# Scores and key transposes as one matmul, and the causal mask moved to VectorE

## The diff under test

One matmul per head multiplies the keys with a strided operand of two blocks, an identity that is copied ahead of `z` and the queries, so that its result holds token-major keys beside the scores, in banks 4 and 7. The mask product goes away. VectorE multiplies the scores with a 0/1 triangle into a new tile, and then multiplies that with the exponential, bounded by one. The token-major values go to bank 6, one step earlier, and the fillers are spread anew.

```diff
-M_FILL = ((2, 1, 1, 1), (2, 2, 1, 1), (2, 2, 1, 1), (2, 2, 1, 1), (2, 1, 0, 0))
+M_FILL = ((1, 1, 3), (2, 1, 3), (2, 1, 3), (2, 1, 3), (2, 1, 0))
...
+            nc.gpsimd.tensor_copy(z_all[:, 0:P], ident).then_inc(s_idc, 1)
...
                 def weighted_keys(p):
-                    act.wait_ge(s_tk, NP * l + p + 1)
+                    act.wait_ge(s_sw, NP * l + p + 1)
...
-                        ins = A(ktok[0:r, h], psum[0:r, 7, h * MD:(h + 1) * MD], ACT.Copy, scale=gT[0:r, p, 0, h:h + 1])
+                        keys_out = psum[0:r, (4, 7)[h // 2], h % 2 * 256:h % 2 * 256 + P]
+                        ins = A(ktok[0:r, h], keys_out, ACT.Copy, scale=gT[0:r, p, 0, h:h + 1])
...
                     dve.wait_ge(s_swp, NP * l + p + 1)
+                    if l or p:
+                        dve.wait_ge(s_sw, NP * l + p)
...
+                    for k in range(2):
+                        scores = psum[0:r, (4, 7)[k], :].rearrange("p (h b t) -> p h b t", h=2, b=2)[:, :, 1, 0:r]
+                        ins = V.tensor_tensor(causal[0:r, 2 * k:2 * k + 2, 0:r], scores, tri, ALU.mult)
...
-                    V.tensor_tensor(sw[0:r, :, 0:r], ch(4, p)[0:r], eexp[0:r, :, 0:r], ALU.mult).then_inc(s_sw, 1)
+                    V.scalar_tensor_tensor(sw[0:r, :, 0:r], eexp[0:r, :, 0:r], 1.0, causal[0:r, :, 0:r], ALU.min,
+                                           ALU.mult).then_inc(s_sw, 1)
...
                 def scores(p):
                     if p:
                         pe.wait_ge(s_st, NP * l + p)
+                        pe.wait_ge(s_hx, MH * (NP * l + p))
                     for h in range(MH):
-                        ins = M(psum[0:r, 4, head(p, h)], z[:, h, cs], z[:, 4 + h, cs], start=True, stop=True)
+                        at = P + (4 + h) * T + p * P
+                        ident_and_query = z_all[:, 0:2 * at].rearrange("p (b c) -> p b c", b=2)[:, :, 0:P]
+                        out = psum[0:r, (4, 7)[h // 2], h % 2 * 256:(h % 2 + 1) * 256].rearrange("p (b c) -> p b c", b=2)
+                        ins = M(out, z[:, h, cs], ident_and_query, start=True, stop=True)
...
-                    M(e5, rconst[:, R_ID:R_ID + P], wide(R_NEG, p), start=True, stop=False)
                     pe.wait_ge(s_bd, a + 1)
-                    M(e5, acl[:, p * P:(p + 1) * P], bd[:, a % 2, :, 0:r], start=False, stop=True).then_inc(s_e, 1)
+                    M(e5, acl[:, p * P:(p + 1) * P], bd[:, a % 2, :, 0:r], start=True, stop=True).then_inc(s_e, 1)
...
                     fill(l, "m", p, 0)
                     if p:
                         from_state(p)
+                    if p < NP - 1:
+                        if p:
+                            pe.wait_ge(s_ownc, (NP - 1) * l + p)
+                        else:
+                            pe.wait_ge(s_hx, MH * (a + 1))
+                        values(p + 1)
                     fill(l, "m", p, 1)
                     if p < NP - 1:
                         scores(p + 1)
-                        pe.wait_ge(s_hx, MH * (a + 1))
-                        token_major(p + 1, 8, s_tv)
                         exponents(p + 1)
                     fill(l, "m", p, 2)
-                    if p < NP - 1:
-                        pe.wait_ge(s_vev, a + 2)
-                        token_major(p + 1, 0, s_tk)
-                    fill(l, "m", p, 3)
```

More of the change, by code:

```diff
@@ L72 @@
 C_R = 1408
-R_ROW, R_NEG, R_ID = 0, 512, 1024
-R_COLS = 1152
+R_ROW, R_TRI = 0, 512
+R_COLS = 640
 R_BLOCK = 64 + 4
@@ L100, in constants @@
             r[base + h, R_ROW + h * P:R_ROW + (h + 1) * P] = 1.0
-        r[:, R_NEG + h * P:R_NEG + (h + 1) * P] = np.tril(np.full((P, P), -1e30, np.float32), -1)
-    r[:, R_ID:R_ID + P] = np.eye(P)
+    r[:, R_TRI:R_TRI + P] = np.triu(np.ones((P, P), np.float32))
     return c
@@ L150, in hymba_step @@
         qT = place("qT", [P, AJ, T], where=hh_off + upper)
-        z = place("z", [P, 4 * MH, T])
+        z_all = place("z", [P, P + 4 * MH * T])
+        z = z_all[:, P:].rearrange("p (n t) -> p n t", n=4 * MH)
         th = place("th", [P, 4, 4, HALF], F32R, where=top[0] - 4 * MH * T * 4)
@@ L174, in hymba_step @@
         bd = place("bd", [P, 2, MH, P], F32R)
+        causal = place("causal", [P, MH, P])
         ncr = place("ncr", [P, T], F32R)
@@ L269, in hymba_step @@
         s_aoh, s_ao = sem("s_aoh"), sem("s_ao")
-        s_tv, s_vev, s_tk, s_kev = sem("s_tv"), sem("s_vev"), sem("s_tk"), sem("s_kev")
+        s_tv, s_vev, s_kev = sem("s_tv"), sem("s_vev"), sem("s_kev")
         s_e, s_ex, s_swp, s_sw = sem("s_e"), sem("s_ex"), sem("s_swp"), sem("s_sw")
@@ L277, in hymba_step @@
         s_zclear = sem("s_zclear")
+        s_idc = sem("s_idc")
         s_ncr, s_bd = sem("s_ncr"), sem("s_bd")
@@ L506, in exponent_rows @@
                                             "p (h t) -> p h t", h=MH)[:, :, 0:r], ALU.mult).then_inc(s_bd, 1)
+            pool.wait_ge(s_const, 16)
+            nc.gpsimd.tensor_copy(z_all[:, 0:P], ident).then_inc(s_idc, 1)
             pool.wait_ge(s_rcon, 1)
@@ L710, in values @@
                     act.wait_ge(s_tv, NP * l + p + 1)
-                    A(vtok[0:r, :, 0:MD], psum[0:r, 7, :].rearrange("p (h d) -> p h d", h=MH), ACT.Copy).then_inc(s_vev, 1)
+                    A(vtok[0:r, :, 0:MD], psum[0:r, 6, :].rearrange("p (h d) -> p h d", h=MH), ACT.Copy).then_inc(s_vev, 1)
                 def weighted_keys(p):
                     r = rows(p)
-                    act.wait_ge(s_tk, NP * l + p + 1)
+                    act.wait_ge(s_sw, NP * l + p + 1)
                     act.wait_ge(s_gtd, l + 1)
                     for h in range(MH):
-                        ins = A(ktok[0:r, h], psum[0:r, 7, h * MD:(h + 1) * MD], ACT.Copy, scale=gT[0:r, p, 0, h:h + 1])
+                        keys_out = psum[0:r, (4, 7)[h // 2], h % 2 * 256:h % 2 * 256 + P]
+                        ins = A(ktok[0:r, h], keys_out, ACT.Copy, scale=gT[0:r, p, 0, h:h + 1])
                     ins.then_inc(s_kev, 1)
@@ L761, in _ @@
                     fill("m", p, 0)
-                    head_squares(p)
                     if p < NP - 1:
                         values(p + 1)
+                    head_squares(p)
                     fill("m", p, 1)
@@ L771, in _ @@
                     fill("m", p, 2)
-                    fill("m", p, 3)
                 fill("m", NP, 0)
@@ L1339, in weighted @@
                     dve.wait_ge(s_swp, NP * l + p + 1)
+                    if l or p:
+                        dve.wait_ge(s_sw, NP * l + p)
+                    else:
+                        dve.wait_ge(s_rcon, 1)
+                    tri = f(rconst[0:r, R_TRI:R_TRI + r]).rearrange("p (o t) -> p o t", o=1).to_broadcast([r, 2, r])
+                    for k in range(2):
+                        scores = psum[0:r, (4, 7)[k], :].rearrange("p (h b t) -> p h b t", h=2, b=2)[:, :, 1, 0:r]
+                        ins = V.tensor_tensor(causal[0:r, 2 * k:2 * k + 2, 0:r], scores, tri, ALU.mult)
+                    link(ins)
                     dve.wait_ge(s_ex, NP * l + p + 1)
@@ L1439, in _ @@
                 fill("m", NP - 1, 2)
-                fill("m", NP - 1, 3)
                 fill("m", NP, 0, late=False)
@@ L1911, in _ @@
                 head = lambda p, h: slice(h * rows(p), (h + 1) * rows(p))
-                wide = lambda at, p: rconst[:, at:at + MH * P].rearrange("p (h t) -> p h t", h=MH)[:, :, 0:rows(p)]
                 def scores(p):
@@ L1928, in exponents, with values @@
                         pe.wait_ge(s_hx, MH * a)
-                    M(e5, rconst[:, R_ID:R_ID + P], wide(R_NEG, p), start=True, stop=False)
                     pe.wait_ge(s_bd, a + 1)
-                    M(e5, acl[:, p * P:(p + 1) * P], bd[:, a % 2, :, 0:r], start=False, stop=True).then_inc(s_e, 1)
-                def token_major(p, tile, signal):
+                    M(e5, acl[:, p * P:(p + 1) * P], bd[:, a % 2, :, 0:r], start=True, stop=True).then_inc(s_e, 1)
+                def values(p):
                     r = rows(p)
                     for h in range(MH):
-                        ins = TR(psum[0:r, 7, h * MD:(h + 1) * MD], z[:, tile + h, pair_cols(p)], ident)
-                    ins.then_inc(signal, 1)
+                        ins = TR(psum[0:r, 6, h * MD:(h + 1) * MD], z[:, 8 + h, pair_cols(p)], ident)
+                    ins.then_inc(s_tv, 1)
                 part = lambda r, bank, n: psum[0:r, bank, n * (MD + 1):(n + 1) * (MD + 1)]
@@ L1977, in _ @@
                 pe.wait_ge(s_rcon, 1)
+                pe.wait_ge(s_idc, 1)
                 scores(0)
                 exponents(0)
-                token_major(0, 0, s_tk)
                 fill(l, "a", NC, 0)
                 fill(l, "p", 0, 0)
-                pe.wait_ge(s_kev, NP * l + 1)
+                pe.wait_ge(s_ao, NC * (l + 1))
                 pe.wait_ge(s_evac, TILES * l + S_WOA)
-                token_major(0, 8, s_tv)
+                values(0)
                 fill(l, "p", 0, 1)
```

(1 more changed line is left out.)

## The program it belongs to

```python
b = jnp.cumsum(fc, axis=-1)
D = b[..., :, None] - b[..., None, :] + ic[..., None, :]
D = jnp.where(causal, D, NEG)
...
S = jnp.einsum('bhtd,bhsd->bhts', qc, kc) * jnp.exp(D - mt[..., None])
num = jnp.einsum('bhts,bhsd->bhtd', S, vc) + w_inter[..., None] * jnp.einsum('bhvk,bhtk->bhtv', C, qc)
den = jnp.sum(S, axis=-1) + w_inter * jnp.einsum('bhk,bhtk->bht', n, qc)
...
C_new = decay[..., None, None] * C + jnp.einsum('bhs,bhsv,bhsk->bhvk', ws, vc, kc)
```

## The kernel as it stood

| | |
|---|---|
| profiled execution | 1317.47 us, span 1315.7 us |
| TensorE matmul busy | 1296.2 us (99%) |
| TensorE weight load busy | 1264.8 us (96%) |
| VectorE busy | 897.3 us (68%) |
| ScalarE busy | 611.2 us (46%) |
| GpSimd busy | 62.6 us (5%) |
| chain that ended last | TensorE 89%, VectorE 6%, ScalarE 3% |
| granted TensorE clock | 0.999 |

### Its profile

The page is one execution under the profiler, slowest core; times in us unless marked ns, Lnnn a source line. Parts: engine busy times, 40 slices in busy tenths (PEclk is TensorE's granted clock), DMA queues, the critical chain, the costliest instruction groups (busy, mean ns, idle before and its releaser), DMA issues.

```text
span 1315.7 us, 24594 instructions
## 1 busy us (share of the span) xinstructions
PE 1296.2 (99%) x9943; PEld 1264.8 (96%) x9943; DVE 897.3 (68%) x1504; ACT 611.2 (46%) x1134; POOL 62.6 (5%) x43
## 2 busy tenths in 40 slices
PE   7999999999999999999999999999999999999998
PEld 6999899999999999999999998999999999999997
DVE  7776787798586475586666768878965846846734
ACT  6324335488256155165242333456852732822833
POOL 0000001000000000000610000000000000000032
PEclk9999999999999999999999999999999999999999
DMA  7322220223232232222252222212322322322312
GB/s 220 82 71 66 64 65 33 81 72 121 65 97 97 66 94 96 90 69 96 84 123 71 65 65 65 65 33 81 97 97 65 97 97 65 114 77 74 119 65 73
DMA packets 115630, 109.74 MB, mean 83 GB/s; under 512 B 18830, under 2 KB 109398, under 8 KB 115542
## 3 DMA queue, kind: packets, MB, share of 16 engines
q1 hardware_dynamic: 110256, 104.54, 26.3%
q10 hardware_dynamic: 5286, 3.97, 1.0%
HBM read 104.69 MB, written 3.81 MB: 82 GB/s over the span
## 4 chain that ended last, share of the span: by engine, by line
PE 89%; DVE 6%; ACT 3%; issue 1%; DMA 0%; SPq 0%; ACTq 0%; DVEq 0%
PE psum L1717 56%; PE psum L2039 8%; PE psum L2041 8%; PE psum L2040 8%; PE psum L1770 1%; PE psum L1859 1%; PE psum L1955 1%; PE psum L1947 1%; PE psum L1920 1%; PE psum L1936 1%; PE psum L1964 1%; ACT w_hi L545 1%; PE psum L1892 1%; PE psum L1888 1%; PE psum L1877 0%
## 5 line engine op out<-in xcount | busy, mean ns | idle before, releaser
L1717 PE MATMUL psum<-hid_h,w_hi 128*128 128x288 f32 x1232 | 266.6, 297 | 0.0
L1717 PE MATMUL psum<-hid_l,w_hi 128*128 128x288 f32 x1232 | 263.8, 295 | 0.0
L1717 PE MATMUL psum<-hid_h,w_lo 128*128 128x288 f32 x1232 | 263.7, 295 | 0.0
L1717 PEld LDWEIGHTS psum<-hid_h,w_hi 128*128 128x128 f32 x1232 | 197.3, 188 | 1.1 <-issue 0.3
L1717 PEld LDWEIGHTS psum<-hid_h,w_lo 128*128 128x128 f32 x1232 | 197.6, 188 | 0.0
L1717 PEld LDWEIGHTS psum<-hid_l,w_hi 128*128 128x128 f32 x1232 | 197.4, 188 | 0.0
L1717 PE MATMUL psum<-xh,w_hi 128*128 128x288 f32 x800 | 178.9, 305 | 2.8 <-ACT x L590 1.9
L1602 DVE TENSOR_TENSOR tmp<-psum,rms 128x576 f32<-128x576 f32 x63 | 47.7, 758 | 185.9 <-PE psum L1717 185.8
L1717 PE MATMUL psum<-xh,w_lo 128*128 128x288 f32 x800 | 172.1, 296 | 0.0
L1717 PE MATMUL psum<-xl,w_hi 128*128 128x288 f32 x800 | 172.0, 296 | 0.0
L803 ACT ACTIVATE w_hi<-stage 128x1024 fp32r<-128x1024 f32 x64 | 67.7, 1058 | 219.0 <-PE psum L1717 218.2
(11 more groups left out here) (331 smaller groups left out, 2546.8 us busy)
## 6 DMA issues: line engine op xcount, KB each, us to landing
stage<-in_w_up SPq DMA_DIRECT2D x32, 1024.0 KB, 5.6
stage<-in_w_down SPq DMA_DIRECT2D x32, 1024.0 KB, 5.1
stage<-in_w_in SPq DMA_DIRECT2D x18, 1024.0 KB, 5.2
stage<-in_w_in SPq DMA_DIRECT2D x16, 256.0 KB, 4.4
stage<-in_w_out SPq DMA_DIRECT2D x8, 512.0 KB, 6.9
stage<-in_w_out SPq DMA_DIRECT2D x4, 1024.0 KB, 5.7
z<-in_x_prompt SPq DMA_DIRECT2D x4, 512.0 KB, 5.6
out<-z SPq DMA_DIRECT2D x3, 512.0 KB, 2.7
```

The costliest lines, as they stand in the source:

```text
L1717: ins = M(acc[t % 2][:, a, :], lhs(w), mov[:, k, a * HALF:(a + 1) * HALF], start=first and n == 0, stop=last and n == 2)
```

## Measured

The edit cost 0.52% of the run time.

The changed kernel took 1324.16 us (median of five runs, 1323.18 to 1324.51) against 1317.22 us before: a ratio of 1.0052, 95% interval 1.0038 to 1.0067, slower by 6.9 us. Its profiled execution has a span of 1322.2 us, 6.5 us more than before.

What follows compares the result with a forecast made beforehand. TensorE, busy 99% of the span, was taken to bound the kernel. Eight full pairs (+0.16 us) and two short (+0.56 us) add 2.4 us, waits 1.8 us, part perhaps given back: 1320.8 us, range 1318.0 to 1324.0.

Steps and rivals of the forecast that it cites:

- the direction: Whole kernel: slower, at chance 0.66, against 0.26 for within 0.2% and 0.08 for faster.
- the product: TensorE, mLSTM pairs: joined product pays by column, 1.72 us replacing 1.56 us, net +0.16 us in a full pair.
- The mask on VectorE: mLSTM pairs: VectorE's two mask multiplications fall into ScalarE's exponential, three filler units (2.4 us) follow, so off the path.
- The first pair's wait: After each layer's first pair: next values' transposes wait for the head copy, about 0.9 us idle, 1.8 us in all.
- later waits that would shrink: After the first pair's wait: later waits that now shrink may give back part of its 1.8 us.
- The strongest other side: Joined product: load is the limit, 256 columns stream in nearly the time of 128, saving 0.6 us a pair; about 1311 us.

## Looking back

### Why the prediction was wrong: the direction and the product were right, one wait was missed

The kernel before took 1317.2 us and the changed one 1324.2 us. The forecast was 1320.8 us with a range of 1318.0 to 1324.0 us: slower, as it came, but with half of the loss; the time lies just above the range.

**The main cause.** Nearly all of the loss, 6.7 of 6.9 us, lies on TensorE in the mLSTM stage of the two layers, which grew from 58.4 to 61.75 us in each. It has three parts of nearly equal size: the joined product of scores and identity costs 2.3 us more than what it replaces (0.17 us for each of eight full pairs, about 0.5 us for each of two short ones); the wait of the second pair's values for the copy of the first pair's heads, which now stands ahead of their transposes, costs 2.3 us; and the scores' new wait for the head combination, because their result now also fills the bank from which that combination reads, costs 1.9 us. The last 0.2 us comes from a later start of the first pair's values, which now follow VectorE's copy of their tile by 0.15 us; this is read from the traces, and no run isolates it. Leaving out the mask alone did not bring it back, as VectorE then waited for ScalarE's exponential in that time.

**The product: right.** The forecast read from a float32 product of 288 columns (0.243 us a piece) that such a product pays by column, and gave the joined one 1.72 us. It took 1.73 us in a full pair, against 0.89 us for scores, 0.44 us for transposes and 0.23 us for the mask product. A transpose passes over its columns once; an identity that is a block of an ordinary float32 product is passed over twice, and one load of weights less does not make up for it. With the transposes apart again, scores and transposes of a full pair took 1.33 us, 0.40 us less. In the short pair the joined product took 1.87 us even without a wait ahead of it, where the forecast had 1.72 us. The section "TensorE Precision Notes" of the Trainium skill's page FP8 and Floating Point Precision counts four passes for true float32; the trace agrees, since 2 x 0.243 us for 288 columns are four cycles a column at 2.4 GHz, the level of the granted clock there (1.00).

**The mask on VectorE: right, with a limit.** The forecast took VectorE's two 0.42 us operations to be off the path, in the time of ScalarE's exponential. Left out in nine of ten pairs, they changed the total by 0.1 us. This holds only while TensorE is the slower one: with the key transposes apart, the wait for bank 7 later and the first filler forward, leaving them out brought 1.8 us.

**The first pair's wait: right, and a little short.** The forecast gave 0.9 us of idle time a layer to the values' transposes that wait for the head copy, and 0.92 us was measured. It left out that the transposes behind the wait take 0.66 instead of 0.44 us. That makes 2.3 us instead of 1.8 us in two layers. It also left open how much comes back: with one more filler unit ahead of that wait only 1.05 us of it was gained, as the second pair's products then ran into the arrival of VectorE's and ScalarE's results.

**The step that failed.** The forecast listed the waits and stopped after the first pair; a wait in the later pairs stood in its sum at nothing, without a reason. The change also adds a wait to the scores of pairs 3 to 5: they need bank 7, and bank 7 is free only when VectorE has combined the heads. In the older order two filler units and the scores themselves, 1.59 + 0.89 us, lay between the product that feeds this combination and the first step that used the bank again; in the new one the values' transposes and one unit, 0.44 + 0.80 = 1.24 us, against VectorE's 1.14 us and some 0.2 us between the engines at its two ends. The chain of the kernel before, from that product (L1964) over the filler and the scores (L1920) to the step that used the bank (L1936):

```profile
223.24 0.89 PE psum L1964 x8
224.13 1.59 PE psum L1717 x12
225.72 0.89 PE psum L1920 x8
226.61 0.44 PE psum L1936 x4
```

So near to a draw, the wait itself is short, 0.14 us on the chain, but the eight pieces behind it take 1.97 instead of 1.73 us in a full pair. With the wait put behind the first two heads, whose bank 4 is free sooner, the idle time went in all three pairs and the 0.24 us in the two full ones, and the stage fell by 0.97 us in each layer.

The forecast lacked 3.3 us (6.9 us measured, 3.6 us forecast). This wait makes 1.9 us of them, the first pair's wait 0.5 us and the start of the first values 0.2 us. Another 0.6 us is what the forecast took off its own sum (2.4 + 1.8 us) for later waits that would shrink: the parts above leave no room for such a gain, and TensorE's wait for VectorE's gated head outputs in the second pair grew from 0.8 to 1.3 us in total.

The section "Step-by-step: what each phase is for" of the Trainium skill's page TensorE: Matmul & The Clock Gate says that the next weights load while a matmul runs, that the drain of one matmul overlaps the fill of the next, and that an isolated one cannot hide its drain. The trace agrees in kind: behind a wait the group of a full pair takes 0.24 us more, while its pieces otherwise follow each other every 0.216 us. No run here tells loading and draining apart.

**The strongest other side: wrong, as the forecast held.** It had 256 columns pass in nearly the time of 128, which would have given 1311 us. The pieces took 1.73 / 8 = 0.216 us, not 0.111 us.

### What to carry to other kernels

When two results are put into one matmul, price every column at the rate of the more expensive operand type: here a float32 transpose that was made part of a float32 product cost twice its time. Then list each bank that the new output touches and, for each, the last reader and the work that now lies between: a wait that was nearly a draw cost 0.14 us of idle time and 0.24 us of slower start in a full pair, and waiting only ahead of the part that needs the bank took both away.

### What had not been expected of the hardware

- With 128 columns of weights, a group of TensorE products behind even a short wait took 0.2 to 0.26 us more than the same group in a stream (1.97 against 1.73 us, 0.66 against 0.44 us, 1.15 against 0.89 us). In the short pair, with 64 columns of weights, it was 0.04 us (1.91 against 1.87 us). TensorE's entry in the table of waits has only the idle time, at most 0.2 us each for the scores.
- With 64 columns of weights, transposes and float32 products that alternated took 0.23 us a transpose and 0.26 us for the two score pieces; apart from each other the eight score pieces took 0.61 us, 0.15 us for two. With 128 columns alternating cost nothing (0.11 and 0.22 us). Why was not tried.
